# Four pieces of the hyena branch change their place between the matmuls of the in-projection

## The chip, the cores and the metric

One core of one Trainium2 chip. The metric is device time in microseconds (us) of one execution, lower is better. TensorE is written PE (its weight loads PEld), VectorE DVE, ScalarE ACT, GpSimd POOL, SyncE SP.

## The reference, cut to what matters

Two layers of an encoder over two sequences of 256 tokens, everything in fp32:

```
h    = rmsnorm(x)
q, k, v, r, g_lr, hy = split(h @ W_in)              # 1024 -> 3104 columns
x    = x + [gla_group(q,k,v,r,g_lr) ; hyena_group(hy)] @ W_out
x    = x + swiglu(rmsnorm(x))

def hyena_group(u, ...):
    u = short_conv_centred(u, conv_w, conv_b)        # width 3
    v, x1, x2 = split(u)
    z = x1 * fft_long_conv(v, k_freq[0], skip[0])    # order 0
    z = x2 * fft_long_conv(z, k_freq[1], skip[1])    # order 1
    return rmsnorm(z, norm_w)
```

The long convolution is a forward transform of the tokens, a product with the filter's spectrum and an inverse transform, once for each of the two orders and each of the two sequences: four rounds in a layer, numbered 0 to 3.

## The kernel before, in words

**Units.** The in-projection of a layer is 25 units of 128 output columns. A unit's weights (128x1024) come by DMA into `w_raw`; ACT rounds them to `w_hi` (L716), POOL forms the remainder `w_lo` (L1257), and PE runs three passes for each of 8 slices of the inner dimension: 24 matmuls of 512 columns (L2006, L2007, L2008) into bank `t % 2` of PSUM. After the unit ACT takes the bank (`evacuate`); for a unit of the hyena DVE then runs the short convolution as two instructions (L1796, L1800), which set `conv`.

**Side work.** Everything else of the mixer is fitted in between these matmuls by hand, in `side(L, slot, at)`: with `at` 0 after 12 of unit `slot`'s 24 matmuls, with `at` 1 behind the 24th. Tables give the places: `V_AT` (turns of GLA's values), `T_AT` (token turns of the hyena), `D_AT` (forward transforms), `B_AT` (inverse transforms). PE takes its instructions strictly in this order; where one has to wait, all behind it wait. With `at` 1, `side` first issues GLA's own pieces: `attend` (L2280, in slots 8, 12, 16, 20) and a `level_step` (L2217 in slots 4, 8, 12, 16; L2229 and L2239 in slots 5, 9, 13, 17; L2251 in the two slots after those), and then the tables' pieces.

**One round of the hyena.** `turn_tokens(i)` (eight 128x128 turns, L2305) waits for the short convolutions of the four units of `hv` (`conv.at(L, CT)`), the last of which is unit 9; ACT copies the result (`turn_copy`, L1084). `spectrum(2i)` and `spectrum(2i+1)` (L2318) transform it; DVE forms the halves (L1819, L1820), the products with the filter (L1827, L1828, L1832) and the sums (L1837 to L1843), which set `folded`. `back(2i)` and `back(2i+1)` (16 matmuls of 128 columns each, L2332) wait for `folded` and for the turn copies of the next round (they use the same two banks of PSUM), and DVE multiplies their result with the gate (`gating`, L1851).

**GLA's chain beside it.** For head h the levels go round: POOL forms exponents, ACT their exponentials (L1012), DVE the scaled factors (`scaled`, L1768), PE `level_step`, ACT copies (`big_levels` from L1028 on, `queries` L1053), DVE merges levels (`put_levels`, L1783), ACT `near_copy` (L1061), PE `attend`, which waits for that copy (`nearc`). DVE and ACT are strictly in order too: in a slot ACT does `factors`, the rounding of a later unit's weights, the copies of the tables' pieces with `at` 1 of the slot before, GLA's copies, those with `at` 0, and last `evacuate`; DVE does the halves and the short convolution of the unit before, the gating of inverse transforms with `at` 1 of the slot before, `put_levels`, `scaled`, products and sums, and last the halves and the gating of pieces with `at` 0.

Of the kernel before, what the change touches and what calls it, by code (L numbers as in the profile page):

```python
# [65 lines left out]


V_AT = {(7, 0): 0, (11, 1): 1, (16, 0): 2, (17, 0): 3}
T_AT = {(10, 0): 0, (12, 0): 1, (16, 1): 2, (19, 1): 3}
D_AT = {(10, 1): 0, (11, 0): 1, (15, 0): 2, (15, 1): 3, (18, 1): 4, (19, 0): 5, (21, 0): 6, (21, 1): 7}  # L70
B_AT = {(13, 0): (0,), (14, 1): (1,), (18, 0): (2, 3), (20, 1): (4, 5), (23, 1): (6, 7)}


CROSS_AT = ({16: 1, 22: 3}, {11: 0, 19: 2})
# [158 lines left out]
def build(nc, x_d, units_d, pairs_d, par_d, cst_d, mask_d, gain_d, y_d):  # L233
    with ExitStack() as ctx:
# [441 lines left out]
        def _(act):  # L676
# [387 lines left out]
            def v_copy(L, h):  # L1064
                act.wait_ge(vtp.sem, vtp.at(L, h + 1))
                if h == 0:

                    act.wait_ge(scan.sem, scan.at(L, HEADS))
                nc.scalar.activation(v_tok[:, h].rearrange("p t c -> p (t c)"), ps[:, 6 + h % 2, :],
                                     ACT.Copy).then_inc(vtc.sem, 1)  # L1070
# [10 lines left out]
            def turn_copy(L, i):  # L1081
                for t in range(2):
                    act.wait_ge(utp.sem, utp.at(L, 2 * i + t + 1))
                    nc.scalar.activation(u_tok[:, t], ps[:, 6 + t, :], ACT.Copy).then_inc(utc.sem, 1)  # L1084
# [11 lines left out]
            for L in range(DEPTH):  # L1096
                for slot in range(U_OUT):
# [7 lines left out]
                    if (slot - 1, 1) in V_AT:  # L1105
                        v_copy(L, V_AT[slot - 1, 1])
                    if (slot - 1, 1) in T_AT:
                        turn_copy(L, T_AT[slot - 1, 1])
                    if (slot - 1, 1) in D_AT:
# [32 lines left out]
                    if (slot, 0) in V_AT:  # L1142
                        v_copy(L, V_AT[slot, 0])
                    if (slot, 0) in T_AT:
                        turn_copy(L, T_AT[slot, 0])
                    if (slot, 0) in D_AT:
# [283 lines left out]
        def _(v):  # L1430
# [357 lines left out]
            def short_conv(L, t):  # L1788
                kind, i = KINDS[t]
                if kind not in BRANCH:  # L1790
                    return
                c = BRANCH[kind] + i
                b = ps[:, t % 2, :].rearrange("p (s t) -> p s t", s=NSEQ)
                v.wait_ge(mid.sem, mid.at(L, CONVS[t]))
                a = dve.next()
                nc.vector.scalar_tensor_tensor(out=u_seq[:, c, :, 1:SEQ], in0=b[:, :, 0:SEQ - 1],  # L1796
                                               scalar=par[:, C_CW + c:C_CW + c + 1], in1=u_seq[:, c, :, 1:SEQ],
                                               op0=ALU.mult, op1=ALU.add).then_inc(dve.sem, 1)
                v.wait_ge(dve.sem, a)
                nc.vector.scalar_tensor_tensor(out=u_seq[:, c, :, 0:SEQ - 1], in0=b[:, :, 1:SEQ],  # L1800
                                               scalar=par[:, C_CW + 24 + c:C_CW + 25 + c],
                                               in1=u_seq[:, c, :, 0:SEQ - 1],
                                               op0=ALU.mult, op1=ALU.add).then_inc(conv.sem, 1)
# [26 lines left out]
            def direct_products(L, i):  # L1830
                v.wait_ge(crossd.sem, crossd.at(L, i + 1))
                nc.vector.tensor_tensor(spec[:, 0:4], spec[:, 0:4], kf[:, i // 2], ALU.mult).then_inc(muld.sem, 1)  # L1832
# [12 lines left out]
            def gating(L, n):  # L1845
                o, s, b = n // 4, n // 2 % 2, n % 2
                v.wait_ge(conv.sem, conv.at(L, CONVS[KINDS.index((("x1", "x2")[o], 2 * b + 1))]))
                v.wait_ge(invp.sem, invp.at(L, n + 1))
                z = u[:, 4 * (o + 1) + 2 * b:4 * (o + 1) + 2 * b + 2, SEQ * s:SEQ * s + SEQ]
                z = z.rearrange("p c (t e) -> p c t e", e=2)  # L1850
                nc.vector.tensor_tensor(z, ps[:, 6 + b, :].rearrange("p (c e t) -> p c t e", c=2, e=2), z, ALU.mult)\  # L1851
                    .then_inc(gated.sem, 1)
# [24 lines left out]
            for L in range(DEPTH):  # L1877
                for slot in range(U_OUT):
# [15 lines left out]
                    if slot and slot != LATE_CONV:  # L1894
                        short_conv(L, slot - 1)
                    for n in B_AT.get((slot - 1, 1), ()):
                        gating(L, n)
# [39 lines left out]
                    if slot in DIRECT_AT[1]:  # L1937
                        direct_products(L, DIRECT_AT[1][slot])
                    for n in B_AT.get((slot, 0), ()):
                        gating(L, n)  # L1940
# [61 lines left out]
        def _(pe):  # L2002
# [255 lines left out]
            def turn_v(L, h):  # L2258
                t = KINDS.index(("v", h))
                pe.wait_ge(evac.sem, evac.at(L, EVACS[t]))  # L2260
                if h == 0:
                    pe.wait_ge(kfs.sem, kfs.at(L, 2 if L else 1))
                if h in (1, 2):

                    pe.wait_ge(prd.sem, prd.at(L, h))
                if h == 3:
                    pe.wait_ge(utc.sem, utc.at(L, 6))
                for n in range(TT):
                    last = nc.tensor.transpose(ps[:, 6 + h % 2, P * n:P * n + P], u[:, 8 + h, tok(n)], ident)
                last.then_inc(vtp.sem, 1)  # L2270
# [20 lines left out]
            def turn_tokens(L, i):  # L2291

                o, s = divmod(i, 2)
                if i < 2:
                    pe.wait_ge(conv.sem, conv.at(L, CT))
                    pe.wait_ge(vtc.sem, vtc.at(L, i + 1))
                    pe.wait_ge(kfs.sem, kfs.at(L, 2))
                else:
                    pe.wait_ge(gated.sem, gated.at(L, 2 * s + 2))
                    pe.wait_ge(vtc.sem, vtc.at(L, HEADS if s else 3))  # L2300
                if i:
                    pe.wait_ge(prd.sem, prd.at(L, i))
                for t in range(2):
                    for c in range(CT):
                        last = nc.tensor.transpose(ps[:, 6 + t, P * c:P * c + P],  # L2305
                                                   u[:, 4 * o + c, SEQ * s + t:SEQ * s + SEQ:2], ident)
                    last.then_inc(utp.sem, 1)

            def spectrum(L, n):
                i, d = divmod(n, 2)  # L2310
                if d:
                    pe.wait_ge(ecp.sem, ecp.at(L, i + 1))
                else:
                    pe.wait_ge(utc.sem, utc.at(L, 2 * i + 2))
                    if i:
                        pe.wait_ge(gated.sem, gated.at(L, 2 * i))
                for f in range(2):
                    last = nc.tensor.matmul(ps[:, 6 + f, :], dft[:, f, d], u_tok[:, d], start=True, stop=True)  # L2318
                last.then_inc(ufp.sem, 1)

            def back(L, n):
                i, b = divmod(n, 2)
                pe.wait_ge(folded.sem, folded.at(L, i + 1))
                if i < 3:

                    pe.wait_ge(utc.sem, utc.at(L, 2 * i + 4))
                if i == 1:
                    pe.wait_ge(vtc.sem, vtc.at(L, HEADS))
                for c in range(2):
                    for e in range(2):  # L2330
                        for f in range(2):
                            last = nc.tensor.matmul(ps[:, 6 + b, SEQ * c + P * e:SEQ * c + P * e + P],  # L2332
                                                    even_odd[e][f][:, P * (2 * b + c):P * (2 * b + c) + P],
                                                    inv[:, 2 * e + f], start=f == 0, stop=f == 1)
                last.then_inc(invp.sem, 1)
# [9 lines left out]
            def side(L, slot, at):  # L2345
# [20 lines left out]
                if (slot, at) in V_AT:  # L2366
                    turn_v(L, V_AT[slot, at])
                if (slot, at) in T_AT:
                    turn_tokens(L, T_AT[slot, at])
                if (slot, at) in D_AT:  # L2370
                    spectrum(L, D_AT[slot, at])
                for n in B_AT.get((slot, at), ()):
                    back(L, n)
# [268 lines left out]
```

## Time and profile before

| | |
|---|---|
| median of 3 runs | 1246.21 us (1244.27 to 1246.93) |
| the profiled execution: its own time | 1245.52 us |
| its span, first to last instruction | 1243.7 us |
| granted TensorE clock, mean | 0.998 |
| busy share PE, PEld, DVE, ACT, POOL | 99%, 82%, 58%, 59%, 61% |
| chain that ended last, by engine | PE 86%, DVE 8%, ACT 4% |

Each row of a timeline below is one instruction, or several of the same line merged (x4): start in us from the span's start, duration (of the merged ones from the first start to the last end), engine, line, operation, tiles, shapes; a bracket at the end is the idle time of the engine before it. Matmuls overlap: the distance between the starts of two matmuls, and not the duration of one, says what they cost.

### The profile page before, as it was taken

Reading aid. Unit: us, or ns where it says so; the run is one execution under the profiler, and the core shown is the slowest. Engines: PE = TensorE matmul, PEld = TensorE weight load, DVE = VectorE, ACT = ScalarE, POOL = GpSimd, SP = SyncE. Lnnn points to the kernel's source line nnn. Section 1 sums busy time; section 2 is a strip of 40 time slices with the busy share of each in tenths; the row PEclk is TensorE's granted clock in tenths of the full one; section 3 lists DMA queues with packets and bytes.
Section 4 is the critical chain, followed back from the end, with each engine's and each line's share of the span. In section 5 each row is a group of like instructions: output and inputs, shape, how many; then the busy total and the mean of one; then the engine's idle time right before and its main releaser. Section 6 shows DMA issues by size and latency. Waiting matters only on the chain.

```text
span 1243.7 us, 21588 instructions
## 1 busy us (share of the span) xinstructions
PE 1227.4 (99%) x8224; PEld 1022.6 (82%) x8224; DVE 726.2 (58%) x1072; ACT 729.1 (59%) x1345; POOL 756.9 (61%) x618
## 2 busy tenths in 40 slices
PE   8999999999999999999999999999999999999997
PEld 6767787889988888888887777788898888888886
DVE  6846576677777777300068465664867777760004
ACT  6766655448577767532266756554576777763333
POOL 3755653547488667866527666328265666778661
PEclk9999999999999999999999999999999999999999
DMA  6211111251323322332222212114122222324232
GB/s 240 81 52 53 69 52 69 69 191 52 102 103 103 102 102 85 118 104 97 97 77 69 69 52 70 67 54 141 63 86 102 103 102 103 116 77 139 92 102 85
DMA packets 31496, 115.31 MB, mean 93 GB/s; under 512 B 3489, under 2 KB 4001, under 8 KB 31010
## 3 DMA queue, kind: packets, MB, share of 16 engines
q1 hardware_dynamic: 31394, 113.93, 26.6%
q8 instruction: 66, 1.08, 0.4%
q14 instruction: 36, 0.29, 0.1%
HBM read 111.82 MB, written 2.10 MB: 92 GB/s over the span
## 4 chain that ended last, share of the span: by engine, by line
PE 86%; DVE 8%; ACT 4%; issue 2%; POOL 0%; DMA 0%; POOLq 0%; ACTq 0%; DVEq 0%
PE ps L2166 19%; PE ps L2173 11%; PE ps L2006 6%; PE ps L2025 6%; PE ps L2028 6%; PE ps L2026 6%; PE ps L2008 6%; PE ps L2007 6%; PE ps L2332 2%; PE ps L2318 2%; PE ps L2019 2%; PE ps L2017 2%; PE ps L2022 2%; PE ps L2192 1%; PE ps L2169 1%
## 5 line engine op out<-in xcount | busy, mean ns | idle before, releaser
L1257 POOL TENSOR_TENSOR w_lo<-w_raw,w_hi 128x1024 fp32r<-128x1024 f32 x104 | 254.7, 2450 | 260.3 <-ACT w_hi L716 203.5
L716 ACT ACTIVATE w_hi<-w_raw 128x1024 fp32r<-128x1024 f32 x108 | 114.0, 1056 | 173.8 <-PE ps L2028 157.8
L2166 PE MATMUL ps<-h_parts,w_hi 128*128 128x512 f32 x576 | 204.9, 398 | 0.0
L2173 PE MATMUL ps<-h_parts,w_lo 128*128 128x256 f32 x672 | 188.8, 281 | 0.0
L2006 PE MATMUL ps<-h_parts,w_hi 128*128 128x512 f32 (+1 forms) x392 | 166.2, 424 | 1.9 <-POOL w_lo L1257 1.0
L2166 PE MATMUL ps<-sum_parts,w_hi 128*128 128x512 f32 x432 | 156.3, 402 | 0.0
L2008 PE MATMUL ps<-h_parts,w_lo 128*128 128x512 f32 (+1 forms) x392 | 151.9, 388 | 0.0
L2007 PE MATMUL ps<-h_parts,w_hi 128*128 128x512 f32 (+1 forms) x392 | 151.3, 386 | 0.0
L2173 PE MATMUL ps<-sum_parts,w_lo 128*128 128x256 f32 x528 | 148.4, 281 | 0.0
L1262 POOL TENSOR_TENSOR w_lo<-w_raw,w_hi 128x512 fp32r<-128x512 f32 x60 | 77.7, 1296 | 97.6 <-ACT w_hi L702 97.6
L702 ACT ACTIVATE w_hi<-ps 128x512 fp32r<-128x512 f32 x160 | 94.6, 597 | 61.0 <-DVE ps L1518 39.0
L2166 PEld LDWEIGHTS ps<-h_parts,w_hi 128*128 128x128 f32 x576 | 108.2, 188 | 26.7
L2173 PEld LDWEIGHTS ps<-h_parts,w_lo 128*128 128x128 f32 x672 | 127.2, 189 | 0.0
L1262 POOL TENSOR_TENSOR w_lo<-u,w_hi 128x512 fp32r<-128x512 f32 x68 | 88.1, 1298 | 60.2 <-ACT w_hi L702 60.2
L1488 DVE TENSOR_TENSOR w_lo<-w_raw,w_hi 128x1024 fp32r<-128x1024 f32 x4 | 4.9, 1226 | 203.2 <-ACT w_hi L716 203.2
L1482 DVE TENSOR_TENSOR w_lo<-ps,w_hi 128x512 fp32r<-128x512 f32 x160 | 109.7, 686 | 9.9 <-ACT w_hi L702 7.5
L2025 PE MATMUL ps<-w_hi,hid_hi 128*128 128x512 f32 x258 | 100.6, 390 | 0.0
L2026 PE MATMUL ps<-w_lo,hid_hi 128*128 128x512 f32 x258 | 100.4, 389 | 0.0
L2173 PEld LDWEIGHTS ps<-sum_parts,w_lo 128*128 128x128 f32 x528 | 100.0, 189 | 0.2
L2166 PEld LDWEIGHTS ps<-sum_parts,w_hi 128*128 128x128 f32 x432 | 81.2, 188 | 20.4 <-issue 0.7
L2006 PEld LDWEIGHTS ps<-h_parts,w_hi 128*128 128x128 f32 x392 | 73.8, 188 | 22.9 <-issue 7.3
L2007 PEld LDWEIGHTS ps<-h_parts,w_hi 128*128 128x128 f32 x392 | 73.9, 188 | 18.0 <-issue 5.3
(300 smaller groups left out, 2844.1 us busy)
## 6 DMA issues: line engine op xcount, KB each, us to landing
w_raw<-in_units SPq DMA_DIRECT2D x110, 512.0 KB, 3.2
u<-in_pairs SPq DMA_DIRECT2D x44, 512.0 KB, 3.9
w_raw<-in_pairs SPq DMA_DIRECT2D x40, 512.0 KB, 4.1
x<-in_x SPq DMA_DIRECT2D x4, 512.0 KB, 6.4
gain<-in_gain SPq DMA_DIRECT2D x4, 512.0 KB
spec<-in_pairs SPq DMA_DIRECT2D x4, 512.0 KB, 5.1
out_y<-x SPq DMA_DIRECT2D x3, 512.0 KB, 2.6
par<-in_par SPq DMA_DIRECT2D x1, 1214.5 KB, 8.0
```

The source lines that it names most:

```text
L702: nc.scalar.activation(item_tile(L, j, 0), item_raw(j), ACT.Copy).then_inc(item_hi.sem, 1)
L716: nc.scalar.activation(w_tile(g, 0), w_raw[:, g % RAW], ACT.Copy).then_inc(s_hi, 1)
L1257: nc.gpsimd.tensor_tensor(w_tile(g, 1), w_raw[:, g % RAW], w_tile(g, 0).bitcast(F32), ALU.subtract).then_inc(s_lo, 1)
L1262: nc.gpsimd.tensor_tensor(item_tile(L, j, 1), item_raw(j), item_tile(L, j, 0).bitcast(F32), ALU.subtract).then_inc(item_lo_p.sem, 1)
L1482: nc.vector.tensor_tensor(item_tile(L, j, 1), item_raw(j), item_tile(L, j, 0).bitcast(F32), ALU.subtract).then_inc(item_lo_v.sem, 1)
L2006: nc.tensor.matmul(out, hi, act_hi, start=start, stop=False)
L2007: nc.tensor.matmul(out, hi, act_lo, start=False, stop=False)
L2008: return nc.tensor.matmul(out, lo, act_hi, start=False, stop=stop)
L2025: nc.tensor.matmul(ps[:, banks[n], :], act_hi, hi[:, half(n)], start=start, stop=False)
L2026: nc.tensor.matmul(ps[:, banks[n], :], act_hi, lo[:, half(n)], start=False, stop=False)
L2166: nc.tensor.matmul(both(m, p).rearrange("p (v t) -> p v t", v=2), hi[:, cols], factor[m][:, :, k], start=start and k == 0, stop=False, ski ...
L2173: last = nc.tensor.matmul(both(m, p)[:, FIRST] if p >= WIDE else out, lo[:, cols], factor[m][:, 0, k], start=False, stop=k == KT // 2 - 1, ...
```

## The change

Two token turns and three inverse transforms (one pair counts as one entry of the table) change their places. Token turn 0 goes from the middle of unit 10 to the end of unit 9, token turn 1 from the middle to the end of unit 12, inverse transform 0 from the middle to the end of unit 13, and inverse transforms 2 and 3 from the middle of unit 18 to the end of unit 17. The copies by ACT and the gating by DVE that belong to them move with them, in those engines' own order. No instruction is added or removed, and no DMA.

```diff
-T_AT = {(10, 0): 0, (12, 0): 1, (16, 1): 2, (19, 1): 3}
+T_AT = {(9, 1): 0, (12, 1): 1, (16, 1): 2, (19, 1): 3}
-B_AT = {(13, 0): (0,), (14, 1): (1,), (18, 0): (2, 3), (20, 1): (4, 5), (23, 1): (6, 7)}
+B_AT = {(13, 1): (0,), (14, 1): (1,), (17, 1): (2, 3), (20, 1): (4, 5), (23, 1): (6, 7)}
```

## Rows read from the trace of the kernel before

**Rows 1.** Profile page: PE's busy time (part 1), POOL's costliest group (part 5).
```profile
PE 1227.4 (99%) x8224; PEld 1022.6 (82%) x8224; DVE 726.2 (58%) x1072; ACT 729.1 (59%) x1345; POOL 756.9 (61%) x618
...
L1257 POOL TENSOR_TENSOR w_lo<-w_raw,w_hi 128x1024 fp32r<-128x1024 f32 x104 | 254.7, 2450 | 260.3 <-ACT w_hi L716 203.5
```

**Rows 2.** Timeline of PE, layer 0, start and middle of unit 10.
```profile
100.23 0.50 PE L2006 MATMUL ps<-h_parts,w_hi 128*128 128x512 f32 x1
100.57 0.39 PE L2007 MATMUL ps<-h_parts,w_hi 128*128 128x512 f32 x1
...
102.86 0.40 PE L2008 MATMUL ps<-h_parts,w_lo 128*128 128x512 f32 x1
...
104.28 0.39 PE L2007 MATMUL ps<-h_parts,w_hi 128*128 128x512 f32 x1
```

**Rows 3.** Timelines of ACT and DVE, layer 0, behind unit 9.
```profile
98.96 0.78 ACT L997 ACTIVATE u<-ps,par 128x512 f32<-128x512 f32 x1 [3.15 <-PE ps L2008]
...
100.55 0.75 DVE L1800 SCALAR_TENSOR_TENSOR u<-ps,par,u 128x510 f32<-128x510 f32 x1
```

**Rows 4.** Timeline of PE, layer 1, start of unit 10.
```profile
711.36 0.50 PE L2006 MATMUL ps<-h_parts,w_hi 128*128 128x512 f32 x1
```

**Rows 5.** Timeline of PE, layer 0, middle and end of unit 12.
```profile
121.05 0.40 PE L2008 MATMUL ps<-h_parts,w_lo 128*128 128x512 f32 x1
...
122.47 0.39 PE L2007 MATMUL ps<-h_parts,w_hi 128*128 128x512 f32 x1
...
124.78 0.39 PE L2008 MATMUL ps<-h_parts,w_lo 128*128 128x512 f32 x1
125.11 2.05 PE L2280 MATMUL ps<-v_tok,amat 128*128 128x128 f32 x16
```

**Rows 6.** Timelines of DVE and ACT, layer 0, from unit 11 to unit 12.
```profile
114.69 1.22 DVE L1819 TENSOR_TENSOR spec<-prod,ps 128x1024 f32<-128x1024 f32 x1 [2.35 <-PE ps L2318]
...
119.47 2.29 DVE L1832 TENSOR_TENSOR spec<-spec,kf 128x2048 f32<-128x2048 f32 x1
...
123.12 0.63 DVE L1783 COPY_PREDICATED near<-mask,ps 128x128 f32<-128x128 uint8 x2
...
123.79 1.27 ACT L1061 ACTIVATE amat<-near 32x128 f32<-32x128 f32 x4 [0.74 <-DVE near L1783]
```

**Rows 7.** Timeline of PE, layer 0, token turn 2 at the end of unit 16.
```profile
163.87 1.22 PE L2305 MATMUL ps<-cst,u 128*128 128x128 f32 x8
...
165.16 0.39 PE L2007 MATMUL ps<-h_parts,w_hi 128*128 128x512 f32 x1
```

**Rows 8.** Timeline of PE, layer 0, inverse transforms 2-3 (mid-unit) and 4-5 (unit end).
```profile
175.41 0.40 PE L2008 MATMUL ps<-h_parts,w_lo 128*128 128x512 f32 x1
...
179.45 0.39 PE L2007 MATMUL ps<-h_parts,w_hi 128*128 128x512 f32 x1
...
202.17 0.71 PE L2332 MATMUL ps<-cst,prod 128*128 128x128 f32 x4 [0.49 <-DVE spec L1843]
...
206.08 0.39 PE L2007 MATMUL ps<-h_parts,w_hi 128*128 128x512 f32 x1
```

**Rows 9.** Timelines of PE, DVE and ACT, layer 0, unit 18.
```profile
172.74 0.50 PE L2006 MATMUL ps<-h_parts,w_hi 128*128 128x512 f32 x1
...
182.06 0.46 PE L2251 MATMUL ps<-query,ring 128*32 128x32 f32 x32
...
173.34 2.09 DVE L1768 TENSOR_TENSOR ring<-g,ps 128x512 f32<-128x512 f32 x3
...
179.49 0.69 DVE L1851 TENSOR_TENSOR u<-ps,u 128x512 f32<-128x512 f32 x1 [1.09 <-PE ps L2332]
...
174.65 0.26 ACT L1028 ACTIVATE near<-ps 128x128 f32<-128x128 f32 x1
...
176.46 1.71 ACT L1053 ACTIVATE query<-ring,sel 128x256 f32<-128x256 f32 x4
```

**Rows 10.** Timeline of POOL, layer 0, during unit 12.
```profile
119.78 4.25 POOL L1257 TENSOR_TENSOR w_lo<-w_raw,w_hi 128x1024 fp32r<-128x1024 f32 x1 [4.08 <-ACT w_hi L716]
```

## The prediction

> **What bounds the kernel now.** I read the page first. PE is busy 1227.4 of 1243.7 us [rows 1], so the time is the length of PE's stream plus the few places where that stream waits. Nothing is added to or taken from the stream; what can change is how much an interruption costs at another place, and which wait PE runs into there. So I went to the timelines, PE's first: find each of the moved pieces, then the instruction that it waits for on DVE or ACT. The reader is to see in each pair of timelines whether the awaited instruction ends before or after PE gets there.
>
> The scale first. In an undisturbed stretch of unit 12, ten matmuls take 124.78 - 122.47 = 2.31 us, 0.23 each [rows 5]. I cost a piece in mid-unit as the distance from the last matmul before it to the second one after it, less two normal distances (0.46). The second one, since the first matmul after other work is followed late: 0.34 instead of 0.23 at a unit's start [rows 2].
>
> **Token turn 0, from the middle of unit 10 to the end of unit 9.** In the middle it costs 104.28 - 102.86 - 0.46 = 0.96 us [rows 2]; that is removed. At its new place it is behind unit 9 and its level step, and PE is free of those at 100.23, where unit 10 now starts [rows 2]. But all eight turns wait for the short convolution of unit 9 itself. ACT takes unit 9's bank at 98.96, right behind the unit, and DVE's second convolution instruction starts at 100.55 and ends at 100.55 + 0.75 = 101.30 [rows 3]. In the middle of unit 10 this was long over. Now PE stands still from 100.23 until about 101.35 (the 0.05 is the distance at which `attend` follows its copy, below): 1.12 us. Behind that come the turns. A turn behind other side work is to be seen at the end of unit 16: from its start to the second matmul of the next unit are 165.16 - 163.87 = 1.29 us [rows 7]. So unit 10's second matmul moves from 100.57 [rows 2] to 101.35 + 1.29 = 102.64, by 2.07, and with the 0.96 saved in the middle PE is late by 1.11 us. Behind the waiting turns on PE's queue stands all of unit 10; nothing else is late, since ACT's and DVE's work of that slot follows PE.
>
> Could the wait be shorter? Its lower bound is zero extra if DVE had the convolution done by 100.23, but ACT's and DVE's three instructions begin with unit 9's last matmul and run without a gap to 101.30, and none of them is touched by the edit. I take 1.11, with 0 as the far bound for the range.
>
> **Token turn 1, from the middle to the end of unit 12.** In the middle it costs 122.47 - 121.05 - 0.46 = 0.96 us [rows 5]; at the end it is 1.29 - 0.34 = 0.95 [rows 2, 7]. By cost alone the move is neutral. But the turn covered something. Behind unit 12 PE does `attend` first, and that waits for ACT's near copies, which end at 123.79 + 1.27 = 125.06; `attend` starts at 125.11, 0.05 later, while the unit's last matmul began at 124.78 and would have let it in at 125.01 [rows 5, 6]. So it already waits, by 0.1. The copies wait for DVE's merge (123.12 + 0.63 = 123.75), and that stands at the end of a run of DVE instructions that starts at 114.69, when PE's spectrum in unit 11 is there [rows 6]. DVE is busy all that way, so the copies can't come earlier with respect to unit 11. Without the turn in its middle unit 12 ends at 125.01 - 0.96 = 124.05, and PE waits 1.06 us for `attend`, to begin it at 125.11 as before. What was saved in the middle is lost in this wait, and the turn at the end is paid in full: PE is late by 0.95 us. Bounds: 0 if the near copies could keep up, 0.95 as worked out; I take 0.95, since nothing that the edit moves stands in front of them on DVE or ACT (ACT loses a copy there, but it was idle for 0.74 before the near copies [rows 6]).
>
> **Inverse transform 0 (middle to end of unit 13) and 2, 3 (middle of 18 to end of 17).** Transforms 2 and 3 cost 179.45 - 175.41 - 0.46 = 3.58 us in mid-unit; 4 and 5, which already stand at a unit's end, take 206.08 - 202.17 = 3.91 to the second matmul of the next unit, less 0.34: 3.57 [rows 2, 8]. The place changes nothing. Their sums are ready at the new places, which come later (unit 13), or follow a level step that itself waits for a DVE instruction behind those sums (unit 17).
>
> What moves with them is DVE's order: the gating now stands in front of `scaled`. Unit 17's case is the sharp one. The transforms start where unit 18 did, at 172.74, and not one normal distance behind 175.41, so 2.9 us earlier [rows 8, 9]. The second gating then starts at 179.49 - 2.9 = 176.6 and ends at 177.3; `scaled`, which ran from 173.34, starts only then, 4.0 us late [rows 9]. Late next: ACT's copies, which began 0.6 us behind the first of the three factors (0.70 each), from 174.65 to 178.6; they run 176.46 - 174.65 = 1.81, and the first query of two halves takes 0.86 (half of 1.71), so it is there at 181.3. PE wants it behind unit 18, at 182.06 as before [rows 9]: 0.8 us to spare. So zero here. A further delay of 1 us on DVE or ACT there would use that up and cost PE 0.2. In unit 13 the same order change does less, since unit 13 itself ends earlier without the transform in it. I take 0 for both, and -0.1 to +0.4 a layer for the range.
>
> **The sum.** 1.11 + 0.95 + 0 = 2.06 us in a layer. Layer 1 repeats the pattern 711.36 - 100.23 = 611.13 us later [rows 2, 4], so twice: 4.1 us. I find no later wait that would take this back: whatever waits further on starts from PE's own work. The profiled execution goes from 1245.52 to 1249.6. It lies 0.7 under the median of the runs shown (1246.21), and the new median follows from the latter: 1246.2 + 4.1 = 1250.3, +0.33%. About 0.2% (2.5 us) is what a measurement of this kernel tells from no change.
>
> **A rule that could make it worse.** DVE's product L1832 started at 119.47, and POOL's remainder at 119.78, which took 4.25 against a mean of 2.45 [rows 1, 6, 10]. So the two slow each other, and here DVE got through first by 0.31 us. The Trainium skill (SBUF — State Buffer, "SBUF: two separate sides") says that DVE with two inputs in SBUF and POOL share a pair of ports as an exclusive lock: whoever starts first holds it for the whole instruction. POOL's delay of 1.8 agrees. By that rule, a POOL instruction that came first would hold DVE up, and the sum would be that of the third rival below; by the rows as they stand it is the 4.1 above.
>
> **Rivals.**
> *Only one of the two waits is real* (0.10): either the convolution or the near copies are there in time. For it: each is a difference of about 1 us between engines. Against it: both ends stand in the rows. Time: 1246.2 + 2 x 1.0 = 1248.2, +0.16%, no change that can be measured.
> *Not slower: moves are free* (0.06). The mechanism is DVE: if its run from 114.69 to the merge ended 1.06 us sooner and the convolution of unit 9 1.12 us sooner, both waits would vanish and PE's stream has its old length: 1246.2. It decides only where DVE has gaps in front of these instructions to close; there are none [rows 3, 6].
> *POOL in front of DVE* (0.06). If POOL's remainder in unit 12 started 0.31 us earlier against DVE, DVE's product could lose up to 2.45 - 0.3 = 2.1, and `attend` with it: 4.3 more in two layers, 1254.6. Against it: both start from PE's unit 11 and nothing in between is moved.
> *Unit 18's cover fails* (0.06): 0.8 us to spare and a delay of 4.0 on DVE; 0.5 to 1 us a layer more, up to 1252.3.
> *The forecast*: 0.72, with its own range 1249.0 to 1251.5.
>
> **Numbers.** Predicted 1250.3. With a spread of some 1 us between medians, the forecast's cases leave 0.08 under +0.2%. Slower: 0.72 x 0.89 + 0.06 + 0.06 + 0.02 of the one-wait case = 0.78. Faster by over 0.2%: no mechanism, 0.02. Same: 0.20. The range, 1247.7 to 1252.2, takes in most of the one-wait case and of the fourth rival.
>
> **What the changed profile would show.** PE stands still behind the level step of unit 9 (L2305 released by DVE L1800), about 1.1 us, in both layers; L2280 behind unit 12 waits about 1 us for ACT L1061; no new wait at L2251 behind unit 18, and `scaled` there some 4 us late. The prediction is wrong if either wait is under 0.3 us, or if a later wait of PE (L2332 for L1843 behind unit 20, 0.49 [rows 8]) shrinks by as much.

## The result, and the profile after

| | before | after |
|---|---|---|
| median of 10 runs each | 1246.34 us (1243.35 to 1248.08) | 1249.21 us (1247.54 to 1250.68) |
| ratio after / before, 95% interval | | 1.0026 (1.0016 to 1.0036) |
| profiled execution: own time, span | 1245.52, 1243.7 us | 1247.85, 1246.1 us |
| granted clock | 0.998 | 0.998 |

The change makes the kernel slower, by 2.9 us as the difference of the medians. Predicted were 1250.3 us, with a range of 1247.7 to 1252.2, and slower with 0.78.

PE's busy time is what it was, 1226.7 us against 1227.4 [rows 1]; only the span grew. First the page of the changed kernel, part 1:

```profile
PE 1226.7 (98%) x8224; PEld 1022.3 (82%) x8224; DVE 721.8 (58%) x1072; ACT 729.0 (59%) x1345; POOL 756.1 (61%) x618
```

So look for waits. The list of PE's waits in the changed kernel (instruction, what released it: us in total, times, longest) has two entries, its second and third, that the kernel before doesn't have; the entry behind them is in both with the same 1.0 us:

```profile
PE ps L2305 <- DVE u L1800: 2.1, 2, 1.1
PE ps L2280 <- ACT amat L1061: 1.9, 2, 0.9
PE ps L2332 <- DVE spec L1843: 1.0, 2, 0.5
```

Twice each, once in each layer. The first wait, in the timeline of PE behind unit 9 (layer 0), and the instruction of DVE that ends it, which answer to [rows 2, 3]:

```profile
97.80 1.07 PE L2239 MATMUL ps<-ring 64*64 64x64 f32 x48
99.92 1.23 PE L2305 MATMUL ps<-cst,u 128*128 128x128 f32 x8 [1.05 <-DVE u L1800]
...
101.21 0.39 PE L2007 MATMUL ps<-h_parts,w_hi 128*128 128x512 f32 x1
...
99.11 0.75 DVE L1800 SCALAR_TENSOR_TENSOR u<-ps,par,u 128x510 f32<-128x510 f32 x1
```

DVE's second convolution instruction of unit 9 ends at 99.86, the turns begin at 99.92. The second wait, PE behind unit 12 and ACT's near copies, against [rows 5, 6]:

```profile
123.45 0.39 PE L2008 MATMUL ps<-h_parts,w_lo 128*128 128x512 f32 x1
124.76 2.05 PE L2280 MATMUL ps<-v_tok,amat 128*128 128x128 f32 x16 [0.93 <-ACT amat L1061]
...
127.39 1.23 PE L2305 MATMUL ps<-cst,u 128*128 128x128 f32 x8
128.37 0.47 PE L2006 MATMUL ps<-h_parts,w_hi 128*128 128x512 f32 x1
...
123.45 1.26 ACT L1061 ACTIVATE amat<-near 32x128 f32<-32x128 f32 x4 [3.61 <-DVE near L1783]
```

The unit's last matmul stands 1.31 us in front of `attend`, where it stood 0.33 in front [rows 5].

**A ruler.** Executions differ in their opening, among the profiled ones of this case by up to 2.7 us (last section): at unit 9's level step, ahead of every moved piece, the profiled execution after is 1.44 us early. To leave that out, take PE's stretch from the level step behind unit 9 (L2229) to the first query step behind unit 18 (L2251), in which all moved pieces lie. Timelines of PE, first the kernel before (its second mark of layer 0 is the 182.06 of [rows 9]), then the changed one:

```profile
98.85 0.46 PE L2229 MATMUL ps<-g 128*32 128x32 f32 x32
...
709.97 0.46 PE L2229 MATMUL ps<-g 128*32 128x32 f32 x32
...
793.16 0.46 PE L2251 MATMUL ps<-query,ring 128*32 128x32 f32 x32
```
```profile
97.41 0.46 PE L2229 MATMUL ps<-g 128*32 128x32 f32 x32
...
182.48 0.46 PE L2251 MATMUL ps<-query,ring 128*32 128x32 f32 x32
...
710.41 0.46 PE L2229 MATMUL ps<-g 128*32 128x32 f32 x32
...
795.47 0.46 PE L2251 MATMUL ps<-query,ring 128*32 128x32 f32 x32
```

Before, the stretch is 83.21 and 83.19 us long; after, 85.07 and 85.06. That is 1.86 and 1.87 us, 3.7 in all (+0.30%), inside the interval of the runs. Outside these two stretches the two traces keep their distance to 0.1 us, but for the openings.

### The profile page after: what moved, and what is told of

It is laid out like the page before. It is cut to its first block, busy times and chain, and to the rows that moved or that the text cites. A ratio compares the mean times of both kernels' runs of the same rounds, so it can differ in the third digit from the quotient of the medians.

```text
span 1246.1 us, 21588 instructions
## 1 busy us (share of the span) xinstructions
PE 1226.7 (98%) x8224; PEld 1022.3 (82%) x8224; DVE 721.8 (58%) x1072; ACT 729.0 (59%) x1345; POOL 756.1 (61%) x618
## 3 DMA queue, kind: packets, MB, share of 16 engines
q8 instruction: 66, 1.08, 0.3%
## 4 chain that ended last, share of the span: by engine, by line
PE 86%; DVE 7%; ACT 4%; issue 2%; POOL 0%; DMA 0%; POOLq 0%; ACTq 0%; DVEq 0%
PE ps L2166 19%; PE ps L2173 10%; PE ps L2006 6%; PE ps L2008 6%; PE ps L2007 6%; PE ps L2025 6%; PE ps L2026 6%; PE ps L2028 6%; PE ps L2332 2%; PE ps L2318 2%; PE ps L2017 2%; PE ps L2019 2%; PE ps L2022 2%; PE ps L2192 1%; PE ps L2169 1%
```

## The experiments

The theory: PE's pieces cost the same at either place; the time goes into waits that moved pieces used to cover (the near copies) or now run into (unit 9's convolution). The rival: a piece costs more at a unit's end. Each of the kernels 1 to 10 was compared with runs of the kernel before on the same chip. "By the ruler" is the loss in both layers' stretches of its one profile; the two layers agree to 0.04 us.

| kernel | by the ruler, us | as a share | ratio of the runs, 95% interval |
|---|---|---|---|
| the change | +3.7 | +0.30% | 1.0026 (1.0016 to 1.0036) |
| 1 turn 0 alone | +2.1 | +0.17% | 1.0017 (1.0008 to 1.0026) |
| 2 turn 1 alone | +1.7 | +0.14% | 1.0016 (1.0007 to 1.0025) |
| 3 inverse transforms alone | +0.6 | +0.05% | 1.0002 (0.9993 to 1.0011) |
| 4 change, turn 0 without its wait | +1.5 | +0.12% | 1.0010 (1.0002 to 1.0019) |
| 5 change, turn 1 first | +2.8 | +0.22% | 1.0026 (1.0017 to 1.0035) |
| 6 both | +0.5 | +0.04% | 1.0012 (1.0003 to 1.0020) |
| 7 change, turn 0 split | +2.3 | +0.18% | 1.0017 (1.0009 to 1.0026) |
| 8 inverse transforms, one reduction earlier | -0.3 | -0.02% | 1.0001 (0.9992 to 1.0010) |
| 9 inverse transforms, two reductions earlier | -1.2 | -0.10% | 0.9998 (0.9989 to 1.0007) |
| 10 change, all three waits gone | -0.4 | -0.04% | 1.0001 (0.9992 to 1.0010) |

Every share by the ruler lies in the interval of the runs beside it.

**1 to 3: one part at a time.**

```diff
 # 1
-T_AT = {(10, 0): 0, (12, 0): 1, ...}
+T_AT = {(9, 1): 0, (12, 0): 1, ...}
 # 2
+T_AT = {(10, 0): 0, (12, 1): 1, ...}
 # 3
+B_AT = {(13, 1): (0,), (14, 1): (1,), (17, 1): (2, 3), ...}
```

> The kernel before with token turn 0 alone at the end of unit 9. Waits (mine): PE stands still about 1.05 us behind unit 9's level step until the short convolution of unit 9 ends, nothing else changes; PE is 1.1 us late in a layer from unit 10 on, 2.2 us in all (+0.18%). Place (rival: a piece costs more at a unit's end than in its middle, whatever it waits for, so the 1.87 us that PE lost in each layer of the changed kernel's profile spread evenly over its four table entries): about 0.5 us in a layer, 0.9 in all (+0.08%).

> The kernel before with token turn 1 alone at the end of unit 12. Waits: the near copies, which the turn used to cover, now keep PE for 0.95 us before the attend of unit 12, and PE is 0.95 us late in a layer, 1.9 in all (+0.15%). Place: 0.5 in a layer, 0.9 in all (+0.08%), and no new wait.

> The kernel before with the three inverse transforms alone at their new places. Waits: they cost the same at either place and their sums are ready: 0 to -0.2 us in a layer, no difference in time; the gating in unit 18 holds the scaled factors up by some 4 us and PE does not notice, with 0.5 to 0.8 us to spare at the queries. Place: 0.9 us in a layer, 1.9 in all (+0.15%).

The two turns cost what the waits say, 1.05 and 0.85 us in a layer by the ruler, and their waits are to be seen alone, as PE's timelines of kernel 1 and of kernel 2 show:

```profile
99.80 1.22 PE L2305 MATMUL ps<-cst,u 128*128 128x128 f32 x8 [1.05 <-DVE u L1800]
```
```profile
124.94 2.05 PE L2280 MATMUL ps<-v_tok,amat 128*128 128x128 f32 x16 [0.95 <-ACT amat L1061]
```

The third result I had not expected: no difference in the runs, but by the ruler +0.3 us in a layer instead of 0 to -0.2. It arises behind unit 13. Kernel 3, PE and then DVE:

```profile
134.95 0.46 PE L2229 MATMUL ps<-g 128*32 128x32 f32 x32 [0.35 <-issue]
...
132.97 1.27 DVE L1768 TENSOR_TENSOR ring<-g,ps 128x512 f32<-128x512 f32 x2
134.16 0.69 DVE L1856 TENSOR_REDUCE oss<-ps 128x4 f32<-128x512 f32 x1
```

The view says "issue", but `level_step` waits in the code for DVE's reduction (`osum`), and that ends at 134.85, 0.1 us ahead of PE's start. Without inverse transform 0 in its middle, unit 13 ends 1.8 us earlier, and PE gets to its level step before DVE does: a third wait. In the change itself it doesn't show, since there token turn 1 makes unit 13 late by more than that.

**4: the first wait taken away.** Token turn 0 leaves the fourth channel tile out and turns the third a second time, so it needs only three convolutions; the order 0 input of sequence 0 is not the reference's.

```diff
-                    pe.wait_ge(conv.sem, conv.at(L, CT))
+                    pe.wait_ge(conv.sem, conv.at(L, CT if i else CT - 1))
...
-                                               u[:, 4 * o + c, SEQ * s + t:SEQ * s + SEQ:2], ident)
+                                               u[:, 4 * o + (c if i else min(c, CT - 2)), SEQ * s + t:SEQ * s + SEQ:2], ident)
```

> The changed kernel, but token turn 0 leaves out the fourth channel tile (unit 9's) and turns the third a second time in its place, so it has to wait for three convolutions only, long done; the same instructions at the same places, part of order 0's input replaced. Waits: no standstill behind unit 9, PE gets the 1.05 us of a layer back, and of the changed kernel's 3.7 us 1.6 stay (+0.13% against the kernel before). Place: the time of the changed kernel, +0.3%.

PE's timeline of kernel 4 behind unit 9:

```profile
97.66 1.07 PE L2239 MATMUL ps<-ring 64*64 64x64 f32 x48
98.66 1.23 PE L2305 MATMUL ps<-cst,u 128*128 128x128 f32 x8
99.64 0.47 PE L2006 MATMUL ps<-h_parts,w_hi 128*128 128x512 f32 x1
```

Same instructions, same place, no wait, and the loss of turn 0 is gone: 3.7 becomes 1.5. The rival predicted no gain.

**5 and 6: the second wait covered again, and both.**

```diff
                 if at == 1:
+                    if slot == 12:
+                        turn_tokens(L, T_AT[slot, at])
                     for h in range(HEADS):
                         if slot == 4 * h + 8:
                             attend(L, h)
...
-                if (slot, at) in T_AT:
+                if (slot, at) in T_AT and (slot, at) != (12, 1):
                     turn_tokens(L, T_AT[slot, at])
```

> The changed kernel with token turn 1 in front of attend and level step at the end of unit 12, not behind them. Waits: the turn covers the near copies again, attend starts when it did; PE gets 0.9 us of a layer back, 2.0 us in all stay (+0.16% against the kernel before), those of turn 0. Place: the time of the changed kernel (+0.3%), since the turn is still at a unit's end.

> The changed kernel with both at once: token turn 0 without the fourth channel tile (the third is turned twice), token turn 1 in front of attend. All four pieces stay at unit ends. Waits: the loss is gone, -0.1 to -0.2 us in a layer by the inverse transforms, the time of the kernel before within 0.1%. Place: +0.3%.

Kernel 5, PE behind units 12 and 13, then ACT:

```profile
125.21 1.11 PE L2305 MATMUL ps<-cst,u 128*128 128x128 f32 x8
126.30 2.05 PE L2280 MATMUL ps<-v_tok,amat 128*128 128x128 f32 x16
...
135.06 0.46 PE L2229 MATMUL ps<-g 128*32 128x32 f32 x32 [0.40 <-issue]
...
124.98 1.26 ACT L1061 ACTIVATE amat<-near 32x128 f32<-32x128 f32 x4 [3.61 <-DVE near L1783]
```

The turn runs while ACT copies. `attend` still starts when the copies let it, 0.06 us behind their end at 126.24, but the view has no idle time of PE in front of it: the wait is filled. But only 0.5 us of a layer come back, not 0.9: with turn 1 out of the way unit 13 is early again, and the third wait takes 0.40 (0.39 in kernel 6). So both expectations missed by that. Kernel 5 was expected at +0.16% and lost 0.22% by the ruler (+0.26% in the runs, whose interval begins at 0.17%). Kernel 6 was expected to gain 0.1 to 0.2 us in a layer and lost 0.2 by the ruler; its runs, at +0.12%, can't tell that from the less than 0.1% that was expected of them.

**7: part of the first wait filled.** A form that leaves nothing out.

```diff
-                    pe.wait_ge(conv.sem, conv.at(L, CT))
+                    pe.wait_ge(conv.sem, conv.at(L, CT if i else CT - 1))
...
+                def turn(t, c):
+                    return nc.tensor.transpose(ps[:, 6 + t, P * c:P * c + P],
+                                               u[:, 4 * o + c, SEQ * s + t:SEQ * s + SEQ:2], ident)
+
+                if i == 0:
+                    for t in range(2):
+                        for c in range(CT - 1):
+                            turn(t, c)
+                    pe.wait_ge(conv.sem, conv.at(L, CT))
+                    for t in range(2):
+                        turn(t, CT - 1).then_inc(utp.sem, 1)
+                    return
```

> The changed kernel with token turn 0 split: its six 128x128 turns of the first three channel tiles before the wait for unit 9's convolution, the two of the fourth behind it. Waits: the six fill about 0.7 of the 1.05 us, so the standstill shrinks to 0.35 and PE gets 0.7 us of a layer back (1.4 in all, +0.19% left). Place: the time of the changed kernel.

PE's steps behind units 9 and 10, kernel 7:

```profile
99.03 0.46 PE L2229 MATMUL ps<-g 128*32 128x32 f32 x32
...
107.46 0.46 PE L2251 MATMUL ps<-query,ring 128*32 128x32 f32 x32
```

The loss behind unit 9 falls from the change's 1.10 to 0.38 us in layer 0: against the kernel before (98.85 and 106.90) PE is 0.18 late at L2229 and 0.56 at the next L2251. That is the 0.7 expected.

**8 and 9: DVE's reductions earlier.** Kernel 8 keeps the turns as before and the inverse transforms as in the change, and puts the reduction of head 2 between the spectrum sums of slot 17; kernel 9 also puts the short convolution of unit 12 behind the reduction of head 1.

```diff
 # 8, in spectrum_sums, behind its second instruction
+                if i == 1:
+                    o_sum(L, 2)
 # 8, at its old place
-                        if slot == 4 * h + 9:
+                        if slot == 4 * h + 9 and h != 2:
                             o_sum(L, h)
 # 9 (beside those of 8) and 10
-                    if slot and slot != LATE_CONV:
+                    if slot and slot not in (13, LATE_CONV):
                         short_conv(L, slot - 1)
...
+                    if slot == 13:                      # behind o_sum
+                        short_conv(L, slot - 1)
```

> The kernel before with the three inverse transforms at their new places (token turns as before) and DVE's reduction of head 2 between the second and third of the four spectrum sums of slot 17 instead of behind the fourth. The level step behind unit 17 waits for that reduction (PE stands 0.4 us there, which the profile puts down to issue). Waits: this gives 0.3 to 0.4 us in a layer, with the inverse transforms 0.5, 1.0 us in all (-0.08%), at the edge of what can be measured; the profile should show unit 17's level step start 0.3 us after the unit's last matmul, not 0.7.

> The kernel before with the three inverse transforms at their new places, DVE's reduction of head 2 between the spectrum sums of slot 17, and DVE's reduction of head 1 in front of the short convolution of unit 12. Three waits: PE gains 0.4 us in a layer behind unit 17, loses nothing behind unit 13, and 0.1 by the inverse transforms: 0.5 us in a layer, 1.0 in all (-0.08%), too little for the runs to tell, but to be read in the profile's timeline. Place: the inverse transforms at unit ends lose 0.3 us in a layer, so nothing is gained.

Behind unit 17 the kernel before has the same disguised wait. Its timelines, PE and DVE, and then those of kernel 8 (whose lines are 2 further):

```profile
170.66 0.39 PE L2008 MATMUL ps<-h_parts,w_lo 128*128 128x512 f32 x1
171.36 0.46 PE L2229 MATMUL ps<-g 128*32 128x32 f32 x32 [0.31 <-issue]
...
170.57 0.68 DVE L1856 TENSOR_REDUCE oss<-ps 128x4 f32<-128x512 f32 x1
```
```profile
171.16 0.39 PE L2010 MATMUL ps<-h_parts,w_lo 128*128 128x512 f32 x1
171.48 0.46 PE L2231 MATMUL ps<-g 128*32 128x32 f32 x32
...
168.71 0.68 DVE L1858 TENSOR_REDUCE oss<-ps 128x4 f32<-128x512 f32 x1
```

The distance from the unit's last matmul to the level step falls from 0.70 to 0.32 us. Kernel 8 still pays for the third wait (0.35 us in the view at L2231 behind unit 13; I had left that out of its expectation, which was a gain of 0.5 in a layer); kernel 9 doesn't, and gains 0.61 us in each layer by the ruler. The runs can't tell 1.2 us from nothing (0.9989 to 1.0007), so a version that beats the kernel before is read from the profile and not shown by the times.

**10: all three waits gone.** Kernel 6 with kernel 9's edit of the short convolution in slot 13; token turn 0 leaves out the fourth channel tile.

> The changed kernel with token turn 0 without the fourth channel tile (the third is turned twice), token turn 1 in front of attend, and in slot 13 DVE's reduction of head 1 and its scaled factors in front of the short convolution of unit 12. All four pieces stay at unit ends. Three waits (mine): with turn 1 out of the way, unit 13 starts as early as in the kernel before and, without inverse transform 0 in its middle, ends 1.8 us earlier; its level step then waits 0.35 us for DVE's reduction, which here comes 1.5 us earlier. So the loss is gone: -0.1 us in a layer by the profile, the time of the kernel before within 0.1%. Place (rival): what is left over without the first two waits, 0.3 us in a layer, is the price of unit ends and stays.

PE and DVE of kernel 10 (lines 2 further on PE):

```profile
133.66 0.46 PE L2231 MATMUL ps<-g 128*32 128x32 f32 x32
...
131.86 0.68 DVE L1856 TENSOR_REDUCE oss<-ps 128x4 f32<-128x512 f32 x1
```

The reduction ends at 132.5, over a microsecond ahead of PE. All four pieces stand at unit ends, and nothing is lost: -0.2 us in a layer. The earlier reduction can't have hidden a price of the places, since in the kernel before PE does not wait behind unit 13 either (DVE, then PE; the reduction ends at 133.77):

```profile
133.09 0.68 DVE L1856 TENSOR_REDUCE oss<-ps 128x4 f32<-128x512 f32 x1
...
135.32 0.46 PE L2229 MATMUL ps<-g 128*32 128x32 f32 x32
```

This rules the rival out.

## Why the prediction was right

**Token turn 0.** 1.12 us of wait and 1.11 of loss were predicted; 1.05 of wait in the view came, and 1.10 of loss: the changed kernel's lead of 1.44 us at unit 9 becomes 0.34 at the query step behind unit 10. That step, before and after:

```profile
106.90 0.46 PE L2251 MATMUL ps<-query,ring 128*32 128x32 f32 x32
```
```profile
106.56 0.46 PE L2251 MATMUL ps<-query,ring 128*32 128x32 f32 x32
```

The view counts idle time from the end of PE's last instruction, the prediction from where the next one would start. Counted that way the wait is 1.12: the turns start 2.12 behind L2239 (99.92 - 97.80), and 1.00 behind it where nothing holds them (kernel 4, 98.66 - 97.66). Kernels 1 and 4 show the cause from both sides.

**Token turn 1.** 1.06 and 0.95 were predicted; the view puts 0.93 to the wait (1.08 counted as the prediction counts, from 0.23 behind the unit's last matmul: 124.76 - 123.68), and unit 13 starts 0.98 later against unit 12's `attend` (127.74 - 125.11 = 2.63 before, with 125.11 from [rows 5]; 128.37 - 124.76 = 3.61 after). Unit 13's first matmul before:

```profile
127.74 0.50 PE L2006 MATMUL ps<-h_parts,w_hi 128*128 128x512 f32 x1
```

Kernels 2 and 5 show that it is cover: move the turn in front of `attend` and that wait is filled. So both waits are real, which leaves nothing of the first two rivals.

**Inverse transforms, and the size of the sum.** The transforms were taken as 0, with -0.1 to +0.4. Kernels 1 and 2 together lose 1.04 + 0.84 = 1.88 us in layer 0 and the change 1.86, so beside the two turns they change next to nothing. The sum was 0.2 us a layer too high (2.06 against 1.86), and most of it lies in the turns: turn 0 alone costs 1.04 by the ruler instead of 1.11, turn 1 alone 0.84 instead of 0.95. What was mis-sized is the price of a moved piece, which I counted no further than to the second matmul behind it. In kernel 2, which moves no transform, PE is 0.98 late at the start of unit 13 (128.55 - 124.94 = 3.61 against 2.63 before), but only 0.84 at the ruler's end (182.73 - 124.94 = 57.79 against 182.06 - 125.11 = 56.95):

```profile
128.55 0.47 PE L2006 MATMUL ps<-h_parts,w_hi 128*128 128x512 f32 x1
...
182.73 0.46 PE L2251 MATMUL ps<-query,ring 128*32 128x32 f32 x32
```

In the change the same delay shrinks from 0.98 to 0.77 (182.48 - 124.76 = 57.72); 0.07 of it the change has alone. Why PE wins back these tenths behind a moved piece was not tried.

That the transforms' value was near 0 was partly luck: taken alone they run into the third wait (kernel 3), which my step did not see. I said that their sums are ready and looked at DVE's order behind them, but not at what an earlier end of unit 13 would meet; in the change, turn 1 hides it. So the sentence that whatever waits further on starts from PE's own work holds in the change, but not for the transforms alone: in kernel 3 DVE begins the reduction 34.24 us behind unit 9's step (134.16 - 99.92), as before (133.09 - 98.85), while PE is there earlier.

**The cover in unit 18.** It held as worked out: DVE's scaled factors start 4.0 us late against unit 18's query step, and the queries are still there first. Timelines of DVE, ACT and PE after, against [rows 9]:

```profile
177.18 0.69 DVE L1851 TENSOR_TENSOR u<-ps,u 128x512 f32<-128x512 f32 x1 [1.09 <-PE ps L2332]
177.79 2.09 DVE L1768 TENSOR_TENSOR ring<-g,ps 128x512 f32<-128x512 f32 x3
...
179.10 0.26 ACT L1028 ACTIVATE near<-ps 128x128 f32<-128x128 f32 x1
...
180.91 1.71 ACT L1053 ACTIVATE query<-ring,sel 128x256 f32<-128x256 f32 x4
...
182.48 0.46 PE L2251 MATMUL ps<-query,ring 128*32 128x32 f32 x32
```

The first query is there at 180.91 + 0.86 = 181.8, 0.7 us ahead of PE (predicted 0.8).

**POOL and DVE.** Their order in unit 12 did not turn round. DVE's product and POOL's remainder in the changed kernel are 0.30 us apart, and POOL's is 4.25 us long as in [rows 10]:

```profile
119.13 2.29 DVE L1832 TENSOR_TENSOR spec<-spec,kf 128x2048 f32<-128x2048 f32 x1
...
119.43 4.25 POOL L1257 TENSOR_TENSOR w_lo<-w_raw,w_hi 128x1024 fp32r<-128x1024 f32 x1 [3.94 <-ACT w_hi L716]
```

So no run shows the 2.1 us of that rival. But the kernel before has a place where POOL comes first (POOL, then DVE):

```profile
160.94 1.71 POOL L1362 TENSOR_TENSOR ring<-cum,bt 128x256 f32<-128x256 f32 x1
...
162.09 2.70 DVE L1832 TENSOR_TENSOR spec<-spec,kf 128x2048 f32<-128x2048 f32 x1
```

POOL has 160.94 + 1.71 - 162.09 = 0.56 us left when DVE's product starts, and the product takes 2.70 us instead of the 2.29 in [rows 6], 0.41 more. That goes the way of the lock of the Trainium skill (SBUF — State Buffer, "SBUF: two separate sides"), by which the one that comes second is held until the first is done, though DVE lost 0.15 less than that. So this kernel does show the mechanism of that rival; what did not come is the turned order in unit 12.

**The times.** The median came out 1.1 us under the forecast: 0.4 by the ruler, and the rest is within the interval of the ratio.

## What to carry to other kernels

On an engine that is busy all the time, the place of a piece of side work had its price here through waits, and nothing was lost once they were gone (kernel 10): list for each new place what the piece waits for and when that ends, and for the old place what stood behind the piece and was waiting anyway. Then do the same for what now starts earlier, since the next thing behind it may wait for a third engine; edits whose effects hide one another (turn 1 and inverse transform 0 here) have to be tried apart. Where the openings of executions scatter, measure from one instruction to another around the edit rather than over the whole span.

## What was not expected

A wait of PE that the view books as "issue" (0.28 to 0.40 us at L2229) was a wait for a DVE reduction: moving the reduction removed it, behind unit 17 (kernel 8) and behind unit 13 (kernel 10). The opening of the program, the same instructions in all these kernels, brought PE to unit 9's level step at times up to 2.7 us apart (kernel 4 was 1.58 us early against the kernel before, kernel 9 1.09 late); in kernel 3, 1.57 us of it is one wait of a filter matmul (L2084) for DVE's L1714.
